# Chunkwise recurrence of a two-layer encoder: another order of VectorE, GpSimd and ScalarE work, an inflow scaled in PSUM, third buffers

**Profile.** The page is one execution under the profiler, slowest core; times in us unless marked ns, Lnnn a source line. Parts: engine busy times, 40 slices in busy tenths (PEclk is TensorE's granted clock), DMA queues, the critical chain, the costliest instruction groups (busy, mean ns, idle before and its releaser), DMA issues.

```text
span 2114.7 us, 30133 instructions; the slowest of 8 cores (2094.3 to 2114.7 us)
## 1 busy us (share of the span) xinstructions
PE 1873.1 (89%) x9752; PEld 917.4 (43%) x9932; DVE 867.9 (41%) x1518; ACT 836.0 (40%) x1668; POOL 250.3 (12%) x246
## 2 busy tenths in 40 slices
PE   5799877588999999999999987758889999999996
PEld 4344444344444444444444444434444444444443
DVE  4314999455442111311131387855456121122213
ACT  5237777365321101311123799964543110023202
POOL 0000223300011100110000022240000101011000
PEclk8899988699999999999999978858999999999998
DMA  7633001302056665657543300112203666565761
GB/s 201 136 76 41 2 1 21 109 1 41 1 62 78 80 83 68 109 71 95 75 111 70 40 1 2 21 33 77 41 1 43 87 80 81 69 100 82 125 82 80
DMA packets 183528, 136.40 MB, mean 65 GB/s; under 512 B 4432, under 2 KB 168528, under 8 KB 183376
## 3 DMA queue, kind: packets, MB, share of 16 engines
q0 software_dynamic: 165952, 89.14, 33.1%
q1 hardware_dynamic: 17424, 45.32, 6.8%
HBM read 198.29 MB, written 16.78 MB: 102 GB/s over the span
## 4 chain that ended last, share of the span: by engine, by line
PE 71%; ACT 8%; issue 6%; DMA 6%; DVE 5%; POOL 2%; SPq 1%; ACTq 0%; DVEq 0%; another core or an unknown queue 0%; POOLq 0%
PE ps L303 38%; PE ps L663 14%; PE ps L612 5%; PE ps L418 3%; ACT BIG L900 2%; DVE BIG L1201 2%; DMA WB<-w_gate_up 2%; PE ps L479 2%; DMA WB<-w_down 1%; PE ps L382 1%; ACT BIG L880 1%; PE ps L464 1%; PE ps L480 1%; DMA WB<-w_in 1%; PE ps L317 1%
## 5 line engine op out<-in xcount | busy, mean ns | idle before, releaser
L303 PE MATMUL ps<-hT,WB 128*128 128x512 bf16 x4377 | 1009.0, 389 | 50.8 <-POOL BIG L1373 22.2
L303 PEld LDWEIGHTS ps<-hT,WB 128*128 128x128 bf16 x4480 | 443.9, 100 | 585.4 <-issue 93.6
L939 ACT ACTIVATE BIG<-ps 128x512 f32<-128x512 f32 x176 | 104.4, 597 | 621.5 <-PE ps L303 621.5
L1263 DVE TENSOR_TENSOR BIG<-BIG,ps 128x512 bf16<-128x512 f32 x176 | 120.9, 687 | 460.7 <-PE ps L303 456.6
L663 PE MATMUL ps<-BIG,WB 128*128 128x512 bf16 x1380 | 303.1, 379 | 6.3 <-DMA WB<-w_down 2.6
L663 PEld LDWEIGHTS ps<-BIG,WB 128*128 128x128 bf16 x1408 | 137.5, 98 | 171.9 <-issue 6.7
L1308 POOL DMA_DIRECT2D WB<-w_gate_up x88 | 76.9, 878 | 730.0 <-PE ps L303 456.8
L1279 DVE TENSOR_TENSOR xT<-xT,ps 128x512 f32<-128x512 f32 x64 | 44.0, 688 | 265.4 <-PE ps L663 265.4
L700 ACT ACTIVATE BIG<-xT 128x512 bf16<-128x512 f32 x128 | 74.6, 623 | 114.7 <-DVE xT L1279 69.7
L612 PE MATMUL ps<-BIG,WB 128*128 128x512 bf16 x500 | 114.5, 387 | 6.0 <-DVE BIG L1095 5.4
L1324 POOL TENSOR_TENSOR BIG<-BIG 128x384 bf16<-128x384 f32 (+1 forms) x64 | 75.8, 1184 | 281.7 <-DVE BIG L1201 239.9
(11 more groups left out here) (119 smaller groups left out, 1726.7 us busy)
## 6 DMA issues: line engine op xcount, KB each, us to landing
WB<-w_gate_up POOLq DMA_DIRECT2D x88, 512.0 KB, 8.6
WB<-w_down POOLq DMA_DIRECT2D x16, 1408.0 KB, 11.8
WB<-w_in POOLq DMA_DIRECT2D x18, 512.0 KB, 7.5
BIG<-BIG SPq DMA_DIRECT2D x64, 129.8 KB, 2.4
BIG<-x SPq DMA_DIRECT2D x16, 512.0 KB, 6.3
spill<-xT SPq DMA_DIRECT2D x8, 1024.0 KB, 12.3
xT<-spill SPq DMA_DIRECT2D x8, 1024.0 KB, 12.9
out<-BIG SPq DMA_DIRECT2D x16, 512.0 KB, 3.0
```

The costliest lines, as they stand in the source:

```text
L303: last = e.matmul(bank[0:n, :], wap[:, kc, c0:c0 + n], hT[:, kc, blkslice(blk)], start=kc == 0, stop=kc == KC - 1)
L939: e.activation(out=SIL[gi % 2], in_=PS[(gi % 2) * 2][:], func=AF.Silu).then_inc(*tick("act_ffn", ("fsil", layer, gi)))
L1263: e.tensor_tensor(out=actT[:, j, b2 * 512:(b2 + 1) * 512], in0=SIL[gi % 2], in1=PS[(gi % 2) * 2 + 1][:], op=ALU.mult).then_inc(*tick("dve_ ...
```

**Timings so far.**

| | before |
|---|---|
| median of 3 runs (lowest to highest), us | 2117.1 (2116.6 to 2123.6) |
| profiled execution: own time / span of its slowest core, us | 2116.3 / 2114.7 |
| PE, DVE, ACT, POOL busy, share of the span | 89%, 41%, 40%, 12% |
| carry link, DVE L1201: count, mean of one | 224, 474 ns |
| states product, POOL L1324: count, mean of one | 64, 1184 ns |
| decays of one unit, DVE L1177, at 1304.63 us | 0.15 us |

**Reference program.**

```python
def _chunk_gated_recurrence(q, k, v, g):
    """S_t = diag(exp g_t) S_{t-1} + k_t v_t^T ; o_t = S_t^T q_t, chunkwise."""
    ...
    b = jnp.cumsum(g, axis=3)
    q_in = q * jnp.exp(b)
    k_in = k * jnp.exp(-b)
    scores = jnp.einsum('bhncd,bhnsd->bhncs', q_in, k_in)
    scores = jnp.where(mask, scores, 0.0)
    o_intra = jnp.einsum('bhncs,bhnsv->bhncv', scores, v)
    b_last = b[:, :, :, -1:, :]
    d_state = jnp.einsum('bhncd,bhncv->bhndv', k * jnp.exp(b_last - b), v)
    decay = jnp.exp(b_last[:, :, :, 0, :])

    def step(S, inp):
        ds_n, dec_n, q_n = inp
        o_n = jnp.einsum('bhcd,bhdv->bhcv', q_n, S)
        return dec_n[..., None] * S + ds_n, o_n
...
    f = lb_d + (1.0 - lb_d) * jax.nn.sigmoid(z)      # g is log(f)
    k = (1.0 - lb_d) * jax.nn.sigmoid(-z)
...
    o = forward + backward
    o = o * lax.rsqrt(jnp.mean(o * o, axis=-1, keepdims=True) + EPS) * norm_g
    return o * jax.nn.silu(g_raw)
```

**Change tried.** Scales and gates get a third buffer each, in a part of the output tile that is free in this stage. On VectorE the last carry link of a unit moves, in the first layer behind the next step's mask, in the second behind the third link; the decays move ahead of the scans, and both scans come closer together. In the second layer ScalarE's four scalings of the inflow (`ACT L900`) become one VectorE product in PSUM, and the carry reads PSUM. ScalarE's order within a step is new, with the gate's parts spread between other work in the second layer, and GpSimd makes the product of norm and gate ahead of the states product. In the diff `H_` is a unit's gate buffer, `P_` and `N_` are its scales.

```diff
         EH = [scrf(i * 2048, 512) for i in range(2)]
         CE = scrf(4096, 512)
         PN = [[scrf(6144 + i * 4160 + j * 2080, 520).rearrange("p (n e) -> p n e", n=4) for j in range(2)] for i in range(2)]
+
+        PN3 = mixT[:, 4:6, :].rearrange("p k t -> p (k t)").bitcast(F32)[:, 0:1040]
+        PN.append([PN3[:, j * 520:(j + 1) * 520].rearrange("p (n e) -> p n e", n=4) for j in range(2)])
+        EH.append(mixT[:, 4:6, :].rearrange("p k t -> p (k t)").bitcast(F32)[:, 1040:1552])
+        PN3all = PN3.rearrange("p (a e) -> p a e", e=130)
         PNall = scrf(6144, 2080).rearrange("p (a e) -> p a e", e=130)
         kin = scrb(14464, 512)
         KTs = [scrb(15488 + i * 1024, 512) for i in range(2)]
...
                 if u >= 1:
-                    e.wait_ge(*ev("hGW", layer, u - 1))
+                    e.wait_ge(*(ev("hGW", layer, u - 1) if layer == 0 else ev("hX", layer, u - 1)))
                 else:
                     e.wait_ge(*ev("ca2", layer, 3, 1))
                 for c in range(4):
...
+            def scales(u, j):
...
+                if j == 0:
+                    e.wait_ge(*ev("hC", layer, u))
+                    if u == 0:
+                        e.wait_ge(*ev("hones", layer))
+                    if u == 2:
+                        e.wait_ge(*ev("hones3", layer))
+                    if u >= 3:
+                        e.wait_ge(*ev("hdec", layer, u - 3))
+                        if layer == 0:
+                            e.wait_ge(*ev("hGW", layer, u - 3))
+                        else:
+                            e.wait_ge(*ev("hG", layer, u - 3, 3))
+                        e.wait_ge(*ev("hZ", layer, u - 3))
+                dst = mk_ap(PN[u % 3][j].rearrange("p n e -> p (n e)"), 0, [[130, 4], [65, 2], [1, HB]])
+                e.activation(out=dst, in_=src, func=AF.Exp, scale=-1.0 if j else 1.0).then_inc(
+                    *tick("act_hg", ("hPN", layer, u, j)))
 
             def keys(u):
                 e.wait_ge(*ev("phKT", layer, u))
...
+
                 hd, d, blk, two = UNITS[u]
-                P_, N_ = PN[u % 2]
+                P_, N_ = PN[u % 3]
                 e.wait_ge(*ev("phG", layer, u))
                 for n in range(3 if ends(u) else 4):
                     c = corder(d)[n]
                     w_ = P_[:, c, 0:1] if d else N_[:, c, 128:129]
                     cs = slice(c * 128, (c + 1) * 128)
-                    if u >= 1 and not (n == 3 and ends(u - 1)):
-                        e.wait_ge(*ev("hS", layer, u - 1, n))
+                    if u >= 1:
+
+                        m = corder(UNITS[u - 1][1]).index(c)
...
+                    e.activation(out=hrs[u % 2], in_=hrs[u % 2], func=AF.Exp, scale=-0.5).then_inc(
+                        *tick("act_hg", ("hrstd", layer, u)))
+
+            for part in range(2 if layer == 0 else 4):
+                gate(0, part)
             for s in range(NU + 4):
-                if 1 <= s <= NU:
-                    scales(s - 1)
-                if 2 <= s <= NU + 1:
-                    inflow(s - 2)
-                if s + 1 < NU:
-                    decay(s + 1)
-                if second(s - 4):
-                    rstds(s - 4)
+                now, new, end = 1 <= s <= NU, s + 1 < NU, second(s - 4)
+                if layer == 0:
+                    if end:
+                        rstds(s - 4, 0)
+                        rstds(s - 4, 1)
+                    if now:
+                        scales(s - 1, 0)
+                        scales(s - 1, 1)
+                    if 2 <= s <= NU + 1:
+                        inflow(s - 2)
+                    if second(s - 3):
+                        squares(s - 3)
+                    if new:
+                        gate(s + 1, 0)
+                        gate(s + 1, 1)
+                    if now:
+                        keys(s - 1)
+                    continue
+
+                if end:
+                    rstds(s - 4, 0)
+                if new:
+                    gate(s + 1, 0)
+                if end:
+                    rstds(s - 4, 1)
+                if now:
+                    scales(s - 1, 0)
+                if new:
+                    gate(s + 1, 1)
+                if now:
+                    scales(s - 1, 1)
+                if new:
+                    gate(s + 1, 2)
                 if second(s - 3):
                     squares(s - 3)
-                if 1 <= s <= NU:
+                if new:
+                    gate(s + 1, 3)
+                if now:
                     keys(s - 1)
 
...
+            def inflow(u):
+
+                hd, d, blk, two = UNITS[u]
+                P_, N_ = PN[u % 3]
+                w_ = P_[:, :, 0:1] if d else N_[:, :, 128:129]
+                g_ = PS[5][:].rearrange("p (n d) -> p n d", n=4)
+                e.wait_ge(*ev("phG", layer, u))
+                e.tensor_tensor(out=g_, in0=g_, in1=mk_ap(w_, 0, [[130, 4], [0, 128]]), op=ALU.mult).then_inc(
+                    *tick("dve_hg", *[("hG", layer, u, n) for n in range(4)]))
 
             def carry(u, n):
...
+                g_ = GW[:, cs] if layer == 0 else PS[5][:, cs]
                 dst = Sin[u % 2][:, order[n + 1], :] if n < 3 else Sin[(u + 1) % 2][:, order[0], :]
                 e.wait_ge(*ev("hG", layer, u, n))
                 if n == 0 and starts(u):
-                    e.tensor_copy(out=dst, in_=GW[:, cs]).then_inc(*tick("dve_hg", ("hS", layer, u, n), ("hX", layer, u)))
+                    e.tensor_copy(out=dst, in_=g_).then_inc(*tick("dve_hg", ("hS", layer, u, n), ("hX", layer, u)))
                     return
                 if n > 0:
                     e.wait_ge(*ev("hS", layer, u, n - 1))
                 else:
                     e.wait_ge(*ev("hS", layer, u - 1, 3))
-                e.scalar_tensor_tensor(out=dst, in0=Sin[u % 2][:, c, :], scalar=dec[u % 2][:, c:c + 1], in1=GW[:, cs],
+                e.scalar_tensor_tensor(out=dst, in0=Sin[u % 2][:, c, :], scalar=dec[u % 2][:, c:c + 1], in1=g_,
                                        op0=ALU.mult, op1=ALU.add).then_inc(
                     *tick("dve_hg", ("hS", layer, u, n), ("hX", layer, u)))
 
@@ -1211,27 +1270,32 @@
 
             for s in range(NU + 4):
 
+
                 old, now, new = 2 <= s <= NU + 1, 1 <= s <= NU, s < NU
                 if old:
                     mask(s - 2)
+                if layer == 0:
+                    if 3 <= s <= NU + 2:
+                        carry(s - 3, 3)
+                elif old:
+                    inflow(s - 2)
                 if now:
                     key(s - 1)
                 if old:
                     carry(s - 2, 0)
                 if now:
                     query(s - 1)
+                    decays(s - 1)
+                if new:
+                    scan(s, 1)
                 if old:
                     carry(s - 2, 1)
                 if new:
-                    scan(s, 1)
+                    scan(s, 0)
                 if old:
                     carry(s - 2, 2)
-                if new:
-                    scan(s, 0)
-                if old:
-                    carry(s - 2, 3)
-                if now:
-                    decays(s - 1)
+                    if layer > 0:
+                        carry(s - 2, 3)
                 if second(s - 4):
                     mix(s - 4)
 
...
             for s in range(NU + 4):
+                if second(s - 4):
+                    gates(s - 4)
                 if 2 <= s <= NU + 1:
                     states(s - 2)
-                if second(s - 4):
-                    gates(s - 4)
                 if s == 20:
...
             e.wait_ge(*ev("ctap", layer, 3, 1))
             e.memset(PNall[:, :, HB:HB + 1], 1.0).then_inc(*tick("pool_hg", ("hones", layer)))
+            e.wait_ge(*ev("conv_end", layer))
+            e.memset(PN3all[:, :, HB:HB + 1], 1.0).then_inc(*tick("pool_hg", ("hones3", layer)))
             pool_hg(e, layer)
```

More of the change, by code:

```diff
@@ L841, in act_hg, with gate @@
         def act_hg(e, layer):
-            def decay(u):
+            def gate(u, part):
                 hd, d, blk, two = UNITS[u]
[L844 to L867, removed]
@@ L869, in scales @@
-            def scales(u):
-                src = mk_ap(CE, 0, [[HB, 4], [256, 2], [1, HB]])
[L871 to L881, removed]
+                H_ = EH[u % 3]
@@ new lines, in gate @@
+                if part == 0:
+                    e.wait_ge(*ev("phF", layer, u))
+                    if u >= 3:
+                        e.wait_ge(*ev("hC", layer, u - 3))
+                    elif u == 2:
+                        e.wait_ge(*ev("conv_end", layer))
+                    else:
+                        e.wait_ge(*ev("ctap", layer, 3, 1))
+                    src = PS[u % 2][:].rearrange("p (n a t) -> p n a t", n=4, a=2)
+                    e.activation(out=mk_ap(H_, 0, [[HB, 4], [256, 2], [1, HB]]), in_=src, func=AF.Exp,
```

(59 more changed lines are left out.)

**Forecast.** The order in which VectorE, GpSimd and ScalarE hand work on was taken to bound each unit. Savings of 20 to 30 us in the first layer and 15 to 25 in the second, middle about 44, gave 2073 us, range 2045 to 2110.

**Outcome.** New time over old: 0.992, so faster.

| | before | after |
|---|---|---|
| executions, us | 2115.2 to 2123.6 | 2099.5, 2100.1, 2103.6 |
| ratio after / before | | 0.992, 95% interval 0.989 to 0.9949 |
| profiled execution: own time / span of the slowest core, us | 2116.3 / 2114.7 | 2099.5 / 2097.9 |
| first scan to last mix, first layer, mean of 8 cores, us | 198.2 | 188.5 |
| first scan to last mix, second layer, mean of 8 cores, us | 211.4 | 202.1 |

Two more executions of the changed kernel ran with one die at a lowered clock and are left out. The change is faster by 0.8%, about 17 us; 44 us were forecast, and the time lies inside the stated range of 2045 to 2110 us. The last two lines are measured in each core's trace, from the start of VectorE's first scan to the start of the last mix (the write of a unit's output): 9.7 us and 9.3 us shorter.

What follows compares the result with a forecast made beforehand.

Steps and rivals of the forecast that it cites:

- VectorE's standing still: First layer's recurrence: VectorE's SBUF work stalls beside GpSimd's product, losing about 16 us on carry links and 15 on decays.
- the chain through scales, key, turn and keys: First layer's recurrence: this chain limits it after the change, once 20 to 30 us of its 208 are saved.
- The third buffers: First layer: they remove ScalarE's 22.3 us wait for the states product, a saving that overlaps with VectorE's loss.
- The second layer's inflow: Second layer: ScalarE loses four scalings, 34 us; VectorE gains 32 products, 22 us, about what it is spared.
- The way to the other side: Recurrences: norm product hits key and carry, VectorE's PSUM work stalls too, 22 us come on top: about 2130 us; slower 0.09.

**Why the prediction was right in direction and wrong in size.**

The forecast was 2073 us, 44 us less; 2100 us were measured, 17 less. The main cause of the outcome: ScalarE's new order took back nearly half of what the other parts of the change gave. With ScalarE's order alone put back the changed kernel took 2079.5 us, 0.9823 of the time before, against 0.992 of the whole change; the two recurrences, from the first scan to the last mix (198.2 and 211.4 us before, means of 8 cores), became 34.2 us shorter in all, and with ScalarE's new order only 19.0.

Two steps of the prediction failed: it booked VectorE's standing still as time, and it put the cost of ScalarE's new order at nothing without a reason. Added one after the other, the third buffers take off 8.3 and 4.1 us in the two layers, GpSimd's new order 6.6 us in the first, it and the inflow in PSUM together 11.1 us in the second, VectorE's new order 2.2 and 1.9 us; ScalarE's new order adds 7.4 and 7.8 us. The parts lean on each other, so that another sequence gives other shares: taken out of the whole change, the buffers cost 17.1 and 14.2 us. That the time still fell inside the range of 2045 to 2110 us owes something to luck: the gain that was booked for VectorE's relief came mostly from other parts.

- **VectorE's standing still beside GpSimd, counted as 16 us for the carry and 15 us for the decays of the first layer.** Read rightly, and removed: the carry fell from 474 to 365 ns, the decays from 623 to 154 ns, and VectorE was busy for 23 us less in that layer. It is the first step that failed: these microseconds were booked as time. With VectorE's order put back the carry rose to 473 ns, VectorE's busy time in the first layer from 150 to 166 us, and the layer grew by 2.5 us only; with the scales early, by 2.2 us. The other part of the relief came from GpSimd's order, which took the decays from 623 to 422 ns, 6.4 us, and made the layer 6.6 us shorter, the mix's shorter wait included. What the 31 us would be worth with two buffers was not tried. VectorE had the largest busy time of that stretch, 173 of 197 us, and yet 16 us of it were worth 2.2 to 2.5 us. The Trainium skill, in "Perfetto Trace Analysis", section "Identifying the Most-Contended Engine", takes the engine with the highest occupancy as the one to optimize first; the runs here differ, with these numbers: most of the time freed on VectorE became waits for the other engines.
- **What bounds the unit: the chain through scales, key, turn and keys.** It was named as what would limit the changed kernel (turn is TensorE's transpose of the key, keys ScalarE's copy of it), but the diff was not followed along it. This is the second step that failed. The new order of ScalarE puts the norm's two activations, and in the second layer parts of the next unit's gate, ahead of the scales that the key waits for. In a step with a norm the scan ended at 302.89 us and the scales began at 304.73; over the first layer this distance added up to 38.8 us, and to 19.6 us when that order was put back. VectorE's wait for the scales ahead of the key went from 8.3 us in the first layer to 17.4 us, and to 4.0 us when that order was put back. The cost of this order was not in the sum, and most of the 27 us that were missing lie there: about 20 us by the time, 2100 against 2079.5 us, and 15.2 us by the two stretches.
- **The third buffers, counted as taking away 22.3 us of ScalarE's wait for the states product and as overlapping with VectorE's loss.** The wait did go, and the buffers are the part without which the change loses: with two buffers it took 1.0059 of the time before. They paid 8 and 4 us alone, with the carry at 473 ns, so they did not need VectorE's relief.
- **The second layer's inflow, 34 us less for ScalarE against 22 us more for VectorE.** Measured 36.9 us less busy time of ScalarE in that layer, with the new product on VectorE at 22.2 us. Together with GpSimd's order this gave 11.1 us. Not all of ScalarE's relief is time either: its wait for TensorE ahead of the keys grew from 1.5 to 20.1 us in that layer.
- **The way to the other side: VectorE's PSUM operations stand still beside GpSimd.** They do not: beside GpSimd's states product the mix took 0.74 us, the mask 0.68 us, and a carry link with one operand in PSUM 0.32 us, where the link all in SBUF took 1.07 us. By "SBUF — State Buffer" of the Trainium skill, section "Who interferes with whom", a VectorE instruction with two inputs in SBUF contends with a GpSimd instruction that reads SBUF, and one with at most one SBUF input does not, outside VectorE's two-port modes; the trace agrees, with these numbers. The other half of that fear, that the norm product, now first, would fall on the key and the carry, came true in part: in the changed kernel it falls on one of the two forms of the key, whose mean in the first layer rose from 686 to 952 ns, some 4 us for 16 of them. By itself GpSimd's order was a gain, the 6.6 us above.
- **Left open.** The slow projections of the next gate (3.0 to 3.6 us at a granted clock of 0.5 to 0.6 in some steps of the first layer, 1.7 to 1.9 us at full clock in the others): the run that moved turn and scores ahead of them took 2290 us, since TensorE then stood idle ahead of them, and does not price them. The mean granted clock of the first layer's recurrence, over the 8 cores, is 0.84 in the changed kernel and 0.86 with ScalarE's order put back, so a part of that difference may be the clock's. Which move within ScalarE's order costs how much, and how the 11.1 us of the second layer divide between GpSimd's order and the inflow, was not tried.

**What to carry to other kernels.**

Where several engines hand work on in a loop, follow one unit through the loop and ask of every reordering what now stands ahead of the hand-over that the next engine waits for; here a new order on ScalarE, with two activations of 0.6 us put ahead of the scales, cost 7.4 us in a layer, and 16 us of VectorE's standing still in the same layer 2.2 to 2.5 us. Before a contention is booked as gain, look whether the engine that it slows is the one that the others wait for. A third buffer is a cheap test of whether a chain of releases bounds a loop: here it took 12.4 us off the two recurrences by itself, where the whole change took off 19.0.

**What the runs showed of the hardware.**

A GpSimd product of 128x512 elements took 1.24 us where one of VectorE's scans, both inputs in SBUF, was still running when it began, and 1.05 us where a VectorE instruction that reads PSUM was running, or none. The first two lines are of the kernel before, the other two of the changed one (L1126 is the second scan, L1267 the mix):

```profile
310.27 0.68 DVE L1126 TENSOR_TENSOR_SCAN BIG<-kf_sb,BIG 128x256 f32<-128x256 f32 x1
310.56 1.24 POOL L1324 TENSOR_TENSOR BIG<-BIG 128x512 bf16<-128x512 f32 x1 [4.23 <-DVE BIG L1201]
```

```profile
309.27 0.74 DVE L1267 SCALAR_TENSOR_TENSOR BIG<-ps,cols_sb,BIG 128x512 bf16<-128x512 f32 x1
...
309.55 1.05 POOL L1388 TENSOR_TENSOR BIG<-BIG 128x512 bf16<-128x512 f32 x1 [3.44 <-PE ps L552]
```

In the kernel before 44 of the 48 states products of this size on that core began with some 0.4 us of a scan left, and took 1.25 us in the mean. It is the instruction already running that goes with the longer product, and not one that waits behind it: in the changed kernel eight norm products of the first layer held up a key (1.15 to 1.17 us in place of 0.69) and took 1.16 us themselves, and those with no VectorE instruction beside them took 1.15 to 1.16 us. The mean of all 32 states products in the first layer was 1183 ns with VectorE's order put back and 993 ns with it changed, so GpSimd gained from the placement, too.
